# Norms of three widths: inverse taken on token rows and spread by transposes, first squares on x's rows

## The edit

ScalarE squares the first x on its token rows as they came from memory (tokens on partitions), with the sum over the row accumulated in the same instruction. For the other two norms TensorE sums the squares into one value per token row. In all three the root and the reciprocal are taken of a 128x5 tile, and five transposes of a broadcast column lay the inverse out over the 576 tokens again; ScalarE copies it into `rms`. The sums of x for the first FFN move ahead on VectorE, before the first results. On ScalarE the rounding of the third and fourth unit (`split(2)`, `split(3)`), and that of the second FFN's second unit, move to other places in its order.

```diff
...
         sq, _ = sb("sq", [P, 2, T], at=hid_at + 10 * 4 * T)
+        sq_tok, _ = sb("sq_tok", [P, NT, D], at=hid_at)
         sqsum_0, _ = sb("sqsum_0", [P, T], at=hid_at + 9 * 4 * T)
...
+        def spread_prompt(k):
+            return in_four(ps[:, 6, 0:SEQ]) if k == 1 else ps[:, 0:4, HT:HT + P]
+        def spread_sample(k):
+            return ps[:, 7, 0:NS] if k == 1 else ps[:, 0, HT + P:HT + P + NS]
         def hi_block(u, b):
...
         NORM_BASE = [0, X_FFN1 - DC, X_OUT - DC]
-        SS_THIRD = T // 3
+        ROOT_STEP = (2, 4, 6)
+        ROWS_STEP = (3, 5, 7)
...
             pool.memset(eps_col, EPS).then_inc(S("eps_in"), 1)
+            pool.memset(rms_tok[:, 0, :], 0.0).then_inc(S("eps_in"), 1)
             pool.memset(sq[:, 0, :], 1.0).then_inc(S("eps_in"), 1)
...
-            pool.wait_ge(S("inv_done"), 2)
+            pool.wait_ge(S("rms_step"), ROWS_STEP[1])
             for g in range(2):
...
-                if DC * k + c >= 2:
-                    act.wait_ge(S("sq_added"), DC * k + c - 1)
+                n = DC * (k - 1) + c
+                if n >= 2:
+                    act.wait_ge(S("sq_added"), n - 1)
                 act.activation(sq[:, c % 2, :], xT[:, c, :], ACT.Square).then_inc(S("sq_done"), 1)
...
-            def norm(k):
-                act.wait_ge(S("ss_done"), k + 1)
-                if k == 1:
-                    act.activation(rms_tok[:, 0, :], ps[:, 7, 400:400 + NT], ACT.Sqrt, scale=1.0 / D, bias=eps_col)
-                    act.activation(halves(rms[:, :]), bank_pair(6), ACT.Sqrt, scale=1.0 / D,
-                                   bias=eps_col).then_inc(S("rms_done"), 1)
+            def token_squares():
+                for m in range(4):
+                    act.wait_ge(S(f"quarter_in{m}"), X_IN[m])
+                for t in range(NT):
+                    ins = act.activation(sq_tok[0:rows(t), t, :], xin[0:rows(t), t, :],
+                                         ACT.Square, accum_out=rms_tok[0:rows(t), 0, t:t + 1])
+                ins.then_inc(S("rms_step"), 1)
+            def root(k):
+                if k:
+                    act.wait_ge(S("ss_done"), 2 * k)
                 else:
-                    act.activation(rms[:, :].rearrange("p (m t) -> p m t", m=3), ps[:, 0:3, HT:HT + SS_THIRD], ACT.Sqrt,
-                                   scale=1.0 / D, bias=eps_col).then_inc(S("rms_done"), 1)
+                    act.wait_ge(S("rms_step"), 1)
+                src = ps[:, 7, 400:400 + NT] if k else rms_tok[:, 0, :]
+                act.activation(rms_tok[:, 0, :], src, ACT.Sqrt, scale=1.0 / D, bias=eps_col).then_inc(S("rms_step"), 1)
+            def inverse_rows(k):
+                act.wait_ge(S("ss_done"), 2 * k + 1)
+                act.activation(in_four(rms[:, NS:T]), spread_prompt(k), ACT.Copy)
+                act.activation(rms[:, 0:NS], spread_sample(k), ACT.Copy).then_inc(S("rms_step"), 1)
...
                             first_raw(u)
+                            split(2)
                         if i == 0:
-                            norm(0 if f == 1 else 2)
+                            inverse_rows(0 if f == 1 else 2)
                         if tail is not None:
                             hid_high(tail)
-                        if f == 1:
-                            turned_sums(0, i)
+                        if f == 1 and i == 1:
+                            turned_sums(0, 2)
+                            split(3)
+                            turned_sums(0, 3)
+                        if f == 2 and i == 0:
+                            turned_sums(2, DC // 2 - 1)
                         silu(G)
+                        if f == 1 and i == 0:
+                            turned_sums(0, 0)
+                            turned_sums(0, 1)
                         tail = G
...
                             split_until(first + 8)
+                        if k_next is not None and c == DC - 1:
+                            split_until(first + 7)
                         if c >= 1 and k_next is not None:
...
                 split(at_unit["tok", 1] + 1)
+                inverse_rows(1)
                 act.wait_ge(S("unit_done"), at_unit["tok", 1] + 1)
-                act.wait_ge(S("inv_done"), 2)
                 for i in range(2):
...
                 chunk(2, DC - 2)
+                split(at_unit["gu2", 1])
                 chunk(2, DC - 1)
-                split(at_unit["gu2", 1])
-                turned_sums(2, DC // 2 - 1)
+                root(2)
             act.dma_start(gains[:, :, :], w["gains"]).then_inc(S("gains_in"), 16)
-            act.wait_ge(S("eps_in"), 1)
-            act.activation(rms_tok[:, 0, 0:1], eps_col, ACT.Copy)
+            act.wait_ge(S("eps_in"), 2)
+            act.activation(rms_tok[:, 1, 0:1], eps_col, ACT.Copy)
             act.wait_ge(S("gains_in"), 16)
...
             split(1)
-            for c in range(DC):
-                squared(0, c)
-            split(2)
+            token_squares()
+            root(0)
             ffn(1, 0, 1)
...
             split(at_unit["tok", 0] + 1)
-            norm(1)
+            root(1)
             token_major()
...
                     low(0, c)
-                for c in range(DC):
-                    sq_add(0, c)
+                x_sums(0, 0)
+                inverse(0)
+                x_sums(0, 1)
+                x_sums(0, 2)
...
-                n = DC * k + c
+                n = DC * (k - 1) + c
                 sqsum = sqsums[k]
...
-            def norm(k):
-                dve.wait_ge(S("rms_done"), k + 1)
-                if k == 1:
-                    dve.reciprocal(rms_tok[:, 1, :], rms_tok[:, 0, :])
-                dve.reciprocal(rms[:, :], rms[:, :]).then_inc(S("inv_done"), 1)
-                dve.wait_ge(S("inv_done"), k + 1)
+            def inverse(k):
+                dve.wait_ge(S("rms_step"), ROOT_STEP[k])
+                dve.reciprocal(rms_tok[:, 1, :], rms_tok[:, 0, :]).then_inc(S("inv_done"), 1)
...
                 link(dve.tensor_scalar(b_f[:, i, 4, :], b_f[:, i, 4, :], even, None, ALU.mult))
+                if k == 2 and i == DC // 2 - 1:
+                    inverse(2)
                 link(dve.scalar_tensor_tensor(b_f[:, i, 5, :], x2[:, 1, :], odd, b_f[:, i, 4, :], ALU.mult, ALU.subtract))
...
                                 hid_low(tail)
-                            if f == 1:
-                                x_sums(0, i)
+                            if f == 1 and i == 1:
+                                x_sums(0, 3)
+                                x_sums_low(0, 2)
                             if i == 0:
-                                norm(0 if f == 1 else 2)
+                                dve.wait_ge(S("rms_step"), ROWS_STEP[0 if f == 1 else 2])
                             if ahead is not None:
                                 sums_low(first + 7)
-                            if f == 1 and i == DC // 2 - 1:
-                                x_sums_low(0, i)
                             def between():
-                                if f == 1 and i < DC // 2 - 1:
-                                    x_sums_low(0, i)
-                                elif i == 0:
+                                if f == 1 and i == 1:
+                                    x_sums_low(0, 3)
+                                elif f == 2 and i == 0:
                                     x_sums_low(2, DC // 2 - 1)
                             plain_out(u, i, G, between)
+                            if f == 1 and i == 0:
+                                x_sums_low(0, 0)
+                                x_sums_low(0, 1)
                         tail = G
...
             ffn(1, 0, X_READ, 1)
-            norm(1)
+            inverse(1)
             token_major()
...
-                pe.wait_ge(S("eps_in"), 2)
+                pe.wait_ge(S("eps_in"), 3)
                 for _ in range(4):
...
                 sqsum = sqsums[k]
-                pe.wait_ge(S("sq_added"), DC * (k + 1))
-                if k == 1:
-                    for t in range(NT):
-                        at = slice(TILE_AT[t], TILE_AT[t] + P)
-                        pe.matmul(ps[:, 7, 400 + t:401 + t], sqsum[:, at], ones[:, 0:1], start=True, stop=True)
-                    for h in range(2):
-                        ins = pe.matmul(ps[:, 6 + h, 0:HT], ones, sqsum[:, h * HT:(h + 1) * HT], start=True, stop=True)
-                else:
-                    for m in range(3):
-                        ins = pe.matmul(ps[:, m, HT:HT + SS_THIRD], ones, sqsum[:, m * SS_THIRD:(m + 1) * SS_THIRD],
-                                        start=True, stop=True)
+                pe.wait_ge(S("sq_added"), DC * k)
+                for t in range(NT):
+                    at = slice(TILE_AT[t], TILE_AT[t] + P)
+                    ins = pe.matmul(ps[:, 7, 400 + t:401 + t], sqsum[:, at], ones[:, 0:1], start=True, stop=True)
+                ins.then_inc(S("ss_done"), 1)
+            def spread(k):
```

(20 more changed lines are left out.)

## The computation

```python
def rms_norm(x, g):
    xf = x.astype(jnp.float32)
    y = xf * lax.rsqrt(jnp.mean(xf * xf, axis=-1, keepdims=True) + EPS)
    return (y * g.astype(jnp.float32)).astype(x.dtype)

def swiglu(h, w_gate, w_up, w_down):
    return (jax.nn.silu(h @ w_gate) * (h @ w_up)) @ w_down

def decoder_layer(x, pos, attend, s0, ffn1, mix, ffn2):
    x = x + 0.5 * swiglu(rms_norm(x, ffn1[0]), ffn1[1], ffn1[2], ffn1[3])
    y, k, v, ik, s_new = mixer_block(rms_norm(x, mix[0]), pos, attend, s0, *mix[1:])
    x = x + y
    x = x + 0.5 * swiglu(rms_norm(x, ffn2[0]), ffn2[1], ffn2[2], ffn2[3])
    return x, k, v, ik, s_new
```

## The kernel as it stood

| what | value |
| --- | --- |
| median of 3 runs | 1615.22 us (1612.6 to 1617.05) |
| span of the profiled execution | 1608.0 us |
| TensorE matmul (PE) busy | 1546.5 us, 96% of the span |
| VectorE (DVE) busy | 1108.3 us, 69% |
| ScalarE (ACT) busy | 641.7 us, 40% |
| GpSimd (POOL) busy | 634.8 us, 39% |
| mean granted TensorE clock | 0.987 of full speed |

### Profiler output for the unedited kernel

One profiled execution on the slowest core, in us unless ns is written; L12 is line 12 of the kernel. 1 busy time (PEld: TensorE's weight loads), 2 busy tenths in 40 slices (PEclk: granted clock), 3 DMA queues, 4 the chain that ended last, 5 costly groups with the idle time before them and its releaser, 6 DMA issues. The chain is left out here.

```text
span 1608.0 us, 30555 instructions
## 1 busy us (share of the span) xinstructions
PE 1546.5 (96%) x12306; PEld 1427.7 (89%) x12309; DVE 1108.3 (69%) x1685; ACT 641.7 (40%) x1173; POOL 634.8 (39%) x495
## 2 busy tenths in 40 slices
PE   9899999999999999999999889998998999999998
PEld 7899999999967999988887656668998999999998
DVE  7998877783316789896957443446578988778742
ACT  5455444443354234332244433322244544444431
POOL 4253444446521345512133423345433444444441
PEclk9999999999989999998999999999999999999999
DMA  7133332233611232224243488996222233323322
GB/s 194 54 85 99 93 109 83 83 103 108 206 53 42 68 108 80 79 71 120 77 132 130 159 333 342 420 368 248 87 79 60 73 99 105 93 75 91 109 78 70
DMA packets 195755, 203.67 MB, mean 127 GB/s; under 512 B 6928, under 2 KB 182096, under 8 KB 187168
## 3 DMA queue, kind: packets, MB, share of 16 engines
q1 hardware_dynamic: 175712, 107.91, 23.6%
q0 software_dynamic: 12256, 77.93, 12.6%
q10 hardware_dynamic: 7648, 15.89, 2.6%
HBM read 187.21 MB, written 14.30 MB: 125 GB/s over the span
## 5 line engine op out<-in xcount | busy, mean ns | idle before, releaser
L2296 PE MATMUL ps<-b_lo,w_hi 128*128 128x288 f32 x1064 | 313.7, 295 | 6.4 <-ACT snap L964 3.1
L2298 PE MATMUL ps<-b_hi,w_hi 128*128 128x288 f32 x1064 | 315.5, 296 | 0.0
L711 POOL TENSOR_TENSOR w_lo<-raw,w_hi 128x512 fp32r<-128x512 f32 x114 | 173.8, 1532 | 240.9 <-DVE sum_f L1477 124.6
L696 POOL TENSOR_TENSOR w_lo<-raw,w_hi 128x512 fp32r<-128x512 f32 (+1 forms) x122 | 168.5, 1413 | 248.0 <-ACT w_hi L897 247.9
L897 ACT ACTIVATE w_hi<-raw 128x512 fp32r<-128x512 f32 (+4 forms) x265 | 201.8, 765 | 106.4 <-PE ps L2171 82.1
L2171 PE MATMUL ps<-hid_hi,w_hi 128*128 128x288 f32 x704 | 209.6, 298 | 0.0
L2169 PE MATMUL ps<-hid_lo,w_hi 128*128 128x288 f32 x704 | 208.4, 296 | 0.0
L2170 PE MATMUL ps<-hid_hi,w_lo 128*128 128x288 f32 x704 | 208.1, 296 | 0.0
L2296 PEld LDWEIGHTS ps<-b_lo,w_hi 128*128 128x128 f32 x1064 | 199.8, 188 | 8.3 <-ACT w_hi L897 3.7
L2298 PEld LDWEIGHTS ps<-b_hi,w_hi 128*128 128x128 f32 x1064 | 200.1, 188 | 0.0
L703 POOL TENSOR_TENSOR w_lo<-raw,w_hi 128x512 fp32r<-128x512 f32 x112 | 133.7, 1204 | 155.9 <-ACT w_hi L897 155.0
(11 more groups left out here) (364 smaller groups left out, 3675.4 us busy)
## 6 DMA issues: line engine op xcount, KB each, us to landing
raw<-in_ffn_w_gate SPq DMA_DIRECT2D x44, 512.0 KB, 4.0
raw<-in_ffn_w_up SPq DMA_DIRECT2D x44, 512.0 KB, 5.3
raw<-in_w_in SPq DMA_DIRECT2D x22, 1024.0 KB, 5.3
raw<-in_ffn_w_down SPq DMA_DIRECT2D x48, 384.0 KB, 3.4
gates<-scratch_g ACTq DMA_DIRECT2D x4, 1152.0 KB, 10.0
raw<-in_ffn_w_down SPq DMA_DIRECT2D x16, 256.0 KB, 3.0
raw<-in_w_out SPq DMA_DIRECT2D x4, 1024.0 KB, 5.3
scratch_x<-xT ACTq DMA_DIRECT2D x1, 2304.0 KB, 11.7
```

The costliest lines, as they stand in the source:

```text
L696: ins = pool.tensor_tensor(raw_unit(u, w_lo)[:, part], raw_unit(u, raw)[:, part], hi_unit(u)[:, part].bitcast(F32), ALU.subtract)
L711: pool.tensor_tensor(raw_part(u, m, w_lo), raw_part(u, m, raw), in_four(hi_block(u, b)).bitcast(F32), ALU.subtract).then_inc(S("w_lo_done" ...
L2296: pe.matmul(dst, hi[:, i * P:(i + 1) * P], x_lo, start=begin, stop=False, skip_group_check=True)
L2298: ins = pe.matmul(dst, hi[:, i * P:(i + 1) * P], x_hi, start=False, stop=end, skip_group_check=True)
```

## Expected

The prediction took TensorE to bound the kernel and summed 6.5 us (first FFN's start), 2.5 us (second FFN's start) and about 0.5 us of small things to near 9.5 us: 1605.5 us, range 1600.5 to 1612.

## On the chip

Change in run time: -0.93%.

The changed kernel takes 1597.81 us (median of 6 runs, 1592.77 to 1602.25); the kernel before, run beside it, 1614.31 us (median of 6, 1608.55 to 1617.05). The ratio is 0.9907, 95% interval 0.9887 to 0.9927, so about 15 us (11.8 to 18.2) are gone.

The account below looks back on a forecast made before the run.

Parts of the forecast that it names:

- the stall of 5.4 us and its loss of clock: First FFN's start: TensorE's wait for the fourth unit's low parts and slower matmuls after; 6 to 7 of 7.5 us go.
- the earlier place on ScalarE: First FFN's start: the fourth unit rounded right after the third sum of x, some 6 us earlier, removes most of the stall.
- the reciprocal's 3.75 us at the second FFN's start: Second FFN's start: it stands ahead of VectorE's results and weight sums; with it gone, 2 to 3 us come back.
- 0.5 us of small things: Place not named: small gains besides the two FFN starts, about 0.5 us in the sum.
- the mixer's norm gives nothing by its inverse: Mixer's norm: TensorE does not wait for the inverse there, so nothing is gained.
- TensorE's own work stays even: TensorE, at the norms: transposes replace the matmuls with ones, so its work stays about even.
- the squares fit on ScalarE: ScalarE: five new squares of about 1.06 us each fit into its time waiting for VectorE's additions.
- The feared way to be slower: First FFN: squares, root and table load delay the third unit's rounding; 4 us wait, 2 us clock; about 1620 us; slower 0.05.

## Review

### Why the prediction was right in direction and too small

The main cause: at the start of the first FFN TensorE ran into a queue on VectorE and ScalarE, and two parts of the change clear it only together. VectorE lost the adding up of squares (10.1 us) and the reciprocal of 128x576 (3.75 us), so the sums of x could run in that time and start at 24.78 us instead of 34.10; and ScalarE rounds the fourth weight unit at 44.69 us instead of 52.88. The first FFN then ends 8.1 us earlier. With the rounding moved alone it ended 0.3 us later than before (419.0 against 418.7 us) and the run took 1.0002 of the time before; with the sums of x moved ahead as well, but the old norm kept, 1.0 us earlier and 1.0012 of the time; with the new norm and the early sums but the old place of the rounding, 3.1 us earlier and 0.9933. Both together: 8.1 us earlier and, with the rest of the change, 0.9907. ScalarE's own relief is not what counted: in the changed kernel, too, it waits for VectorE ahead of the first hidden block's silu, for 6.26 us.

- **That the stall of 5.4 us and its loss of clock would go: right, and sized too low.** The prediction priced them at 7.5 us and kept 6 to 7. All of the wait went, and the first FFN gained 8.1 us. The price of the clock had been read from 62 us on, while the clock was already at half between 60 and 62: five matmuls took 1.27 us there, 0.6 us more than at the full rate, which brings the 7.5 to 8.1. And one microsecond was held back by guess, though a rounding some 6 us earlier, as the prediction had it, clears a stall of 5.4; it came 8.2 us earlier.
- **Why it would go: half right.** The prediction put it down to the earlier place on ScalarE. With that alone the run gained nothing, so the time did not fall for that reason alone. The earlier place brings the wait for low parts from 5.4 to 0.4 us, and TensorE then stands for 6.3 us at the next unit, for the last sum of x. The prediction named the norm and the sums of x only as what held the silu, and so the rounding, up; that they bound TensorE one unit later was not in it, nor that VectorE had no room for them with the old norm.
- **That the reciprocal's 3.75 us at the second FFN's start were worth 2 to 3 us: too high for the reciprocal, too low for the stage.** The prediction had TensorE's 2.3 us of waits for low parts hang on it. With a reciprocal of the same size put back alone, the first use of a snapshot came 1.4 us later behind the last update of x than in the changed kernel, and the waits for low parts stayed at 0.3 us. The stage gained 4.1 us in all (4.6 counted from the last update of x). The rest was missed: ahead of its first results VectorE had waited 3.29 us for the root of 128x576 and now waits 0.44 us for the spread inverse; and the second unit is rounded 3.1 us earlier against the last update of x, so that TensorE's wait of 1.0 us for its low parts is gone. How the rest splits between these two was not tried.
- **The "0.5 us of small things": too small.** The prediction overlooked one added rounding at the end of the first FFN. Without it TensorE waits 2.1 us for low parts ahead of the mixer's norm, with it 1.2 us for the update of x; the stage is 1.2 to 2.8 us shorter with it.
- **That the mixer's norm gives nothing by its inverse: the trace agrees.** TensorE has no wait for the inverse there in either profile, and with the new norm but without the added rounding the stage took 41.9 us, as with the old norm (40.5 to 42.1).
- **That TensorE's own work stays even, and that the squares fit on ScalarE: right.** TensorE's busy time is 1542.7 us after 1546.5; the squares end at 26.04 us, and the third unit's rounding starts at 30.27 instead of 33.08. The feared way to be slower, ScalarE held up by squares, did not come about.

So the sum failed in each of its three terms: 6.5 + 2.5 + 0.5 was forecast, and 8.1 + 4.1 + 1.2 = 13.4 us are measured in the stages that the change touches. The rest of the profiled 16.3 us lies almost all in the index stage (2.7 us), in which the change moves no work: there the same wait of 2.7 us, for the same copies, is in both profiles, and kernels with the old norm took anything from 133.3 to 136.0 us. So the change cannot be credited with that part; what makes it differ stays open.

What stays open: which share of VectorE's relief comes from the additions and which from the reciprocal in the first FFN; they were not tried apart. Nor were the new norm and the early rounding tried with the sums of x in their old place, or the changed kernel's exact order of the sums with the old norm.

### What to carry to other kernels

When a wait of the bounding engine is removed, look one unit further: what it meets next can be a chain on another engine that the old wait had covered. Here a stall of 5.4 us turned into one of 6.3 us until the engine behind it was relieved as well. Price a stall with the clock that it costs from the moment work resumes, and go through every line of a diff that moves work in an engine's order, also those far from the change's name.

### What the runs showed of the hardware that was not expected

**VectorE and GpSimd.** In the changed kernel a VectorE operation on 128x288 with both tensors in SBUF, the cores' on-chip memory, takes 1.43 us while GpSimd subtracts low parts; with GpSimd idle, in the changed kernel with the fourth unit's rounding put back, the same operation takes 0.52 us. The timelines of VectorE and GpSimd in the changed kernel, then VectorE's in the other:

```profile
48.15 1.43 DVE L1487 SCALAR_TENSOR_TENSOR b_f<-xT,gains,b_f 128x288 f32<-128x288 f32 x1
...
46.66 5.53 POOL L707 TENSOR_TENSOR w_lo<-raw,w_hi 128x512 fp32r<-128x512 f32 x4 [8.71 <-ACT w_hi L908]
```

```profile
46.53 0.52 DVE L1486 SCALAR_TENSOR_TENSOR b_f<-xT,gains,b_f 128x288 f32<-128x288 f32 x1
...
54.69 0.76 DVE L1562 TENSOR_TENSOR sg<-ps,rms 128x576 f32<-128x576 f32 x1 [0.21 <-PE ps L2209]
```

The last line, which reads one of its inputs from TensorE's accumulators, ran beside GpSimd's low parts (52.57 to 58.58 us) and still took 0.76 us, as in the kernel before with GpSimd idle (0.75). The Trainium skill, page "SBUF — State Buffer", section "Who interferes with whom", says that a VectorE instruction with two inputs in SBUF contends with a GpSimd instruction that reads SBUF, and that one with a single SBUF input outside the two-port modes does not; the traces agree, 1.43 against 0.52 us for the first kind and 0.76 us for the second. This is also why the early rounding is less of a gift than it looks: it starts GpSimd beside the last sum of x.

**The same wait, with and without a loss of clock.** Ahead of the mixer's norm TensorE waits 2.1 us in the kernel before and again in the kernel without the early rounding there. Before, the granted clock stayed at 1.00; in the other it fell to 0.50, the lower of the two levels (1.2 of 2.4 GHz), after the engine had stood still. It also fell to 0.50 in the two kernels with the old norm and another order, which wait 2.1 us there as well and take 42.1 us for the stage instead of 40.5. The busy time behind the wait, before and then without the early rounding (the granted clock is the third number from the end):

```profile
420.00:422.00 2.00, 2.00 (x14) 2.00 (x15) 1.02 (x2) 1.97 (x3) 1.69 (x2) 1.00 1.05 282
```

```profile
413.00:415.00 2.00, 2.00 (x10) 2.00 (x8) 0.00 (x0) 1.98 (x2) 1.70 (x2) 0.50 1.11 340
```

The runs of one kernel differ in the same direction: the changed kernel's six have mean granted clocks from 0.982 (1602.25 us) to 0.991 (1592.77 us), the slower ones with the lower clock. Whether stalls like this one make that difference is not shown, as only one of the six was traced.
